# Norm sums taken with the tokens on the partitions in a two-pass hybrid diffusion layer

## The chip, the cores and the metric

The kernel runs on one core of one Trainium2 chip. The metric is the device time of one execution in microseconds (us). Engines are called as in the profile: PE is TensorE's matmul stream and PEld its weight loads, DVE is VectorE, ACT ScalarE, POOL GpSimd, SP SyncE, whose queue issues the weight loads from memory. A line such as L731 is a line of the kernel before.

## The reference, cut to what matters

One trunk layer is computed for 128 prompt tokens and 256 sample tokens, 384 in all, each 2048 wide. Six RMS norms stand in it, one ahead of each of the three blocks and one behind each:

```python
def rmsnorm(x, g):
    x32 = x.astype(jnp.float32)
    y = x32 * lax.rsqrt(jnp.mean(x32 * x32, axis=-1, keepdims=True) + EPS)
    return (y * g.astype(jnp.float32)).astype(x.dtype)
...
    h = adaln_in(x, g[0], sh(0), sh(1))
    x = x + 0.5 * sh(2) * rmsnorm(swiglu(h, p['w_gate'][0], p['w_up'][0], p['w_down'][0]), g[1])
    h = adaln_in(x, g[2], sh(3), sh(4))
    mix, new_ml, new_ssm = hybrid_mixer(h, p, ml_state, ssm_state, n_seg)
    x = x + sh(5) * rmsnorm(mix, g[3])
    h = adaln_in(x, g[4], sh(6), sh(7))
    x = x + 0.5 * sh(8) * rmsnorm(swiglu(h, p['w_gate'][1], p['w_up'][1], p['w_down'][1]), g[5])
```

`adaln_in` is a norm with scale and shift. `sh` are modulation rows, nine per pass, products of a condition vector with a large matrix. The mixer is an mLSTM group beside a Mamba-2 group.

## The kernel before

Activations lie transposed: the width on the partitions, in `KT` = 16 tiles of 128, the `TOK` = 384 tokens along the free axis. `xT` is the residual, `y` what a block gives. Weights come as 512 KB pieces from SP's queue into eight buffers `w_raw`; ACT rounds a piece to `w_hi` (L1136), POOL takes the rest as `w_lo` (L2157), and PE multiplies each tile three times (L671 to L673). A piece holds 24 such products. Three pieces are prepared ahead of PE. The parts run in this order: modulation units from `w_ada` (the first 16 on PE, L697, with their columns turned by L720), first FFN in loops of 512 hidden columns with a tail of eight down pieces, gates and convolution, the mixer in numbered slots, second FFN, output. Every engine has its program written out by hand, so its order is fixed; semaphores tie the engines.

The six norms are called x0, y1, x1, y2, x2 and y3. An x norm stands ahead of a block, a y norm behind one. Each goes as follows:

- ACT squares one tile at a time into two buffers `sq` (L1143). A buffer is free again when the sum of its tile has run.
- PE adds over the partitions with a product of an all-ones 128x128 matrix and a 128x384 tile (`square_sum`, L731). The result stands on all 128 partitions in one PSUM bank. For y norms the first 12 tiles are added by DVE (L1560) into `sq_acc`, and PE sums that (`added_sum`, L742) and then the last four tiles. For x1 and x2 PE sums all sixteen tiles, as `xT` is updated tile by tile. For x0 POOL adds all tiles and PE sums once. A product in f32 is two records in the profile.
- ACT takes the square root of the whole 128x384 (`root`, L1148), DVE its reciprocal into another bank, `ROOT_BANK` (`inverse_root`, L1500).
- DVE scales each tile by that. In a y norm these are L1545, and POOL (L2170) and DVE (L1541) add the tiles into `xT`, odd tiles on DVE. In an x norm they are L1508; ACT (L1155, L1161), POOL (L2164) and DVE (L1517) then make `xn_hi` and `xn_lo`, and PE begins the next block when the first four tiles are there.

At y1 and x1, and again at y2 and x2, the whole chain of a y norm, the update of `xT` and an x norm follow each other with no block product for PE in between. x0 stands among the modulation units at the start. y3 is followed by the update, PE's output transposes (L1118) and the stores.

The tables of ACT's functions are loaded by an instruction of their own where a function is not among those loaded. Three such loads stand at L1148: at x0, y1 and y3.

Of the kernel before, what the change touches and what calls it, by code (L numbers as in the profile page):

```python
# [17 lines left out]
ALU = mybir.AluOpType  # L18
ACT = mybir.ActivationFunctionType
# [3 lines left out]
P = 128  # L23
D = 2048
KT = D // P
TOK_P, TOK_S = 128, 256
TOK = TOK_P + TOK_S
NCH = TOK // P
# [154 lines left out]
def first_tile(v, q, late=0):  # L183


    g = U * v + q - late - U - 1
    return g // 2 if g >= 0 and g % 2 == 0 and g // 2 < KT else None
# [92 lines left out]
def at(const, i, per):  # L280

    return const if i is None else i * per + const
# [11 lines left out]
class Tally:  # L294
# [5 lines left out]
    def link(self, ins):  # L300

        ins.then_inc(self.sem, 1)
        self.n += 1
        self.eng.wait_ge(self.sem, self.n)


def hybrid_step(nc, A):
    with ExitStack() as ctx:
        def sb(name, shape, dt=F32):
            return ctx.enter_context(nc.sbuf_tensor(name, shape, dt))  # L310

        def sem(name):
            return ctx.enter_context(nc.semaphore(name))
# [13 lines left out]
        idn = sb("idn", [P, P])  # L327
        ones = sb("ones", [P, P])
# [8 lines left out]
        eps = sb("eps", [P, 1])  # L337
# [2 lines left out]
        dbc = sb("dbc", [P, P])  # L340
        small = sb("small", [P, 32])
        stats = sb("stats", [P, NCH, 6])
        AM = sb("AM", [P, 43 * 256])
        AX = xT[:, :, :].rearrange("p k t -> p (k t)")
        PS = ctx.enter_context(nc.psum_tensor("banks", [P, 8, 512], F32))
# [2 lines left out]
        def am(kb, n):  # L348
            return AM[:, int(kb * 256):int(kb * 256) + n]

        def ax(kb, n):
            return AX[:, int(kb * 256):int(kb * 256) + n]
# [3 lines left out]


        sq = am(16, 2 * TOK).rearrange("p (s t) -> p s t", s=2)
        std = am(19, TOK)
        xt = am(20.5, 4 * TOK).rearrange("p (s t) -> p s t", s=4)  # L360

        sg = am(27, 2 * TOK).rearrange("p (s t) -> p s t", s=2)
# [1 line left out]
        sq_acc = hidf[:, 0, :]  # L364
# [36 lines left out]
        def head_set(v):  # L401
            qT = v[:, 0:2 * TOK].rearrange("p (s t) -> p s t", s=2)
            kT = v[:, 2 * TOK:4 * TOK].rearrange("p (s t) -> p s t", s=2)
            ktok = v[:, 4 * TOK:6 * TOK].rearrange("p (c n) -> p c n", c=NCH)
            va = v[:, 6 * TOK:6 * TOK + NCH * VW].rearrange("p (c n) -> p c n", c=NCH)
            return qT, kT, ktok, va
        HS_N = 6 * TOK + NCH * VW
        hset = [head_set(am(0, HS_N)), head_set(ax(0, HS_N))]
        vT = AM[:, HS_N:HS_N + 2 * TOK].rearrange("p (s t) -> p s t", s=2)
        ex_all = am(21.125, 2 * TOK).rearrange("p (d t) -> p d t", d=2)  # L410
# [27 lines left out]
        sq_added_pool = sem("sq_added_pool")  # L438

        sq_ready, sq_added, ss_mm, std_ready, xt_done = sem("sq_ready"), sem("sq_added"), sem("ss_mm"), sem("std_ready"), sem("xt_done")  # L440
        hn_ready, xn_hi_ready, xn_lo_even, xn_lo_odd = sem("hn_ready"), sem("xn_hi_ready"), sem("xn_lo_even"), sem("xn_lo_odd")
        silu_ready, hid_ready = sem("silu_ready"), sem("hid_ready")
        hid_hi_ready, hid_lo_ready = sem("hid_hi_ready"), sem("hid_lo_ready")
# [30 lines left out]
        def wait_pe(eng, p, i=None, per=0):  # L474

            eng.wait_ge(pe_piece, of_piece(N_PE, p, i, per))
# [46 lines left out]
        SQ_ORDER = list(SQ)  # L523
# [10 lines left out]
        def step_of(n, part, i):  # L534

            pieces = ffn_pieces(n, part)
            return 0 if i is None else len(pieces), [(P_PART[n][part] + j, *piece) for j, piece in enumerate(pieces)]

        def tail_of(n):
            return (TAIL1, TAIL2)[n]  # L540
# [13 lines left out]
        ROOT_BANK = psum[5]  # L554

        def sum_bank(name):

            return psum[4 if name == "y2" else 0]
# [28 lines left out]
        with nc.Block() as block:  # L587
# [79 lines left out]
            def _(pe):  # L667
# [45 lines left out]
                def ada_columns(unit, i=None, each=0):  # L713
# [7 lines left out]
                                         start=True, stop=True)  # L721
                    last.then_inc(ada_cols, 1)

                def square_sum(name, k):

                    base, count = SQ[name]
                    pe.wait_ge(sq_ready, base + k + 1)
                    if k == 0 and base:

                        pe.wait_ge(std_ready, SQ_ORDER.index(name))  # L730
                    pe.matmul(sum_bank(name)[:, 0:TOK], ones[:, :], sq[:, (base + k) % 2, :], start=(k == 0),  # L731
                              stop=(k == KT - 1)).then_inc(ss_mm, 1)

                def added_sum(name):

                    base, count = SQ[name]
                    last = KT if name == "x0" else SUMMED
                    pe.wait_ge(*SQ_USED[base + last - 1])
                    if base:

                        pe.wait_ge(std_ready, SQ_ORDER.index(name))
                    pe.matmul(sum_bank(name)[:, 0:TOK], ones[:, :], sq_acc, start=True, stop=(last == KT)).then_inc(ss_mm, 1)  # L742
                    for k in range(last, KT):
                        square_sum(name, k)


                pe.wait_ge(const_ready, 1)
# [10 lines left out]
                for v in range(ADA_FIRST):  # L758
                    for q in range(U):
# [10 lines left out]
                        t = first_tile(v, q)  # L770
# [7 lines left out]
                        for c in range(NCH):  # L778
                            last = pe.transpose(psum[2 + t % 2][:, P * c:P * c + P], x_tok[:, c, P * t:P * t + P], idn[:, :])
# [69 lines left out]
                ffn(0)  # L849
                for k in range(KT):  # L850
                    square_sum("x1", k)


                def conv_transposes(n):
# [218 lines left out]
                for j in range(len(SLOTS)):  # L1073
                    mix_piece(j)
                    for kind, *of in TASKS.get(j, ()):
# [26 lines left out]
                        elif kind == "out":  # L1102
                            head_out(*of)
                added_sum("y2")
                for k in range(KT):
                    square_sum("x2", k)
                ffn(1)

                for kk in range(KT // 4):
                    wait_x(pe, 2, 4 * kk + 2)  # L1110
                    wait_x(pe, 2, 4 * kk + 3)
                    for c in range(NCH):
# [4 lines left out]
                        for j in range(4):  # L1117
                            last = pe.transpose(psum[2 + n % 2][:, P * j:P * j + P], xT[:, 4 * kk + j, P * c:P * c + P], idn[:, :])  # L1118
# [4 lines left out]
            def _(act):  # L1123
                def split(p, i=None, per=0):

                    p = ahead(p)
                    if p is not None:
                        make_hi(p, i, per)
# [16 lines left out]
                def root(name, width):  # L1145

                    act.wait_ge(ss_mm, SUM_AT[name])
                    act.activation(std[:, :], sum_bank(name)[:, 0:TOK], ACT.Sqrt, bias=eps[:, 0:1], scale=1.0 / width).then_inc(std_ready, 1)  # L1148

                def hi_of(stage, tiles=range(KT)):  # L1150

# [12 lines left out]
                def ffn(n):  # L1164
                    def posts(it, s, kind, p_end, i, per):

                        for f in range(2):
                            m = 4 * (FFN_IT * n + it) + 2 * s + f
                            if kind == "g":
                                if f == 0:  # L1170
                                    wait_pe(act, p_end, i, per)
                                if m >= 2:

                                    act.wait_ge(hid_ready, at(m - 1, i, 4))
                                act.activation(sg[:, f, :], psum[f][:, 0:TOK], ACT.Silu).then_inc(silu_ready, 1)
                            else:
                                act.wait_ge(hid_ready, at(m + 1, i, 4))
                                act.activation(hid_hi[:, 2 * s + f, :], hidf[:, f, :], ACT.Copy).then_inc(hid_hi_ready, 1)  # L1178

                    def step(part, it0, i):  # L1180
                        per, pieces = step_of(n, part, i)
                        for p, kind, s, q in pieces:
                            if kind not in "ab":
                                split(p, i, per)
                            if kind in "gu" and q == U - 1:
                                posts(it0, s, kind, p, i, per)

                    for part, it0, times in FFN_PARTS[n]:
                        if times == 1:
                            step(part, it0, None)  # L1190
                        else:
                            with act.Fori(0, times) as i:
                                step(part, it0, i)
                    name = "y3" if n else "y1"
                    added = KT * (FFN_IT * (n + 1) - 1) + (KT if n else 0)
                    for j in range(DOWN):
                        split(tail_of(n) + j)
                        for k in (2 * j, 2 * j + 1):

                            act.wait_ge(y_done, added + k + 1)  # L1200
                            square(name, k, y[:, k, :])
                    root(name, D)


# [31 lines left out]
                for v in range(ADA_FIRST):  # L1236
                    for q in range(U):
                        t = first_tile(v, q)
# [178 lines left out]
                for j, (kind, t, q, u, first, last) in enumerate(SLOTS):  # L1417
# [42 lines left out]
                    if last and kind in "FB":  # L1460
                        base = 2 * OUT_DONE.index(t)
# [10 lines left out]
                for n in range(1, NCH * (KT // 4), 2):  # L1472
                    kk, c = divmod(n, NCH)
# [5 lines left out]
            def _(dve):  # L1479
                own = Tally(dve, dve_step)  # L1480
                link = own.link
# [15 lines left out]
                def inverse_root(name):  # L1497

                    dve.wait_ge(std_ready, SQ_ORDER.index(name) + 1)
                    link(dve.reciprocal(ROOT_BANK[:, 0:TOK], std[:, :]))  # L1500

                def scaled(stage, k):

# [169 lines left out]
                for bank in range(2):  # L1673
                    last = dve.memset(psum[6 + bank][:, :], 0.0)
# [463 lines left out]
                for n in range(0, NCH * (KT // 4), 2):  # L2138
                    kk, c = divmod(n, NCH)
# [218 lines left out]
```

## Time and profile before

| | us |
|---|---|
| median of 3 runs (lowest, highest) | 3206.73 (3204.51, 3207.51) |
| profiled execution, its own time | 3204.82 |
| span of its profile | 3202.9 |

| engine | busy us | share of the span |
|---|---|---|
| PE | 3078.1 | 96% |
| PEld | 2957.6 | 92% |
| POOL | 1837.7 | 57% |
| DVE | 1366.0 | 43% |
| ACT | 983.1 | 31% |

The granted clock of TensorE was 0.977 on average. A stretch in which it is 1.00 runs at 2.4 GHz, one at 0.50 at 1.2 GHz. The profile is one execution; its time lies 1.91 us under the median of the runs. In the timeline equal instructions in a row are merged into one line, with their count; a time in brackets is what the engine waited before, and for whom.

### The profile page before, as it was taken

The numbers are of one execution on the slowest core, as the hardware profiler recorded it, in microseconds if no ns is written. First come the engines' busy times: TensorE is split into PE (matmuls) and PEld (weight loads), VectorE is DVE, ScalarE is ACT, GpSimd is POOL, SyncE is SP. The second block draws the span as 40 slices with busy tenths as digits, with TensorE's granted clock in tenths as the row PEclk, the third lists the DMA queues.
The fourth block names the chain that finished last, engine by engine and source line by source line (L and its number), as shares of the span: only waits on it lengthen the run. The fifth ranks groups of instructions, "written<-read, shape, count | busy, mean of one in ns | idle before, by whom it ended". The sixth has DMA issues, their size and how long they took to land.

```text
span 3202.9 us, 50063 instructions
## 1 busy us (share of the span) xinstructions
PE 3078.1 (96%) x18189; PEld 2957.6 (92%) x18189; DVE 1366.0 (43%) x3074; ACT 983.1 (31%) x1227; POOL 1837.7 (57%) x911
## 2 busy tenths in 40 slices
PE   6799999999999999799999999799999999999996
PEld 2499999999999999699999999699999999999996
DVE  0336665566556665585753353413343111110015
ACT  2232222222222223434432233432222222223222
POOL 2366556655566555446865445566555665666663
PEclk7799999999999999899999999899999999999998
DMA  9967666665656565345444545145554544434441
GB/s 335 296 209 225 196 196 196 223 199 190 210 196 225 196 196 177 124 133 161 139 135 119 124 110 165 60 127 183 170 177 138 164 125 126 129 124 125 127 127 40
DMA packets 537316, 530.13 MB, mean 166 GB/s; under 512 B 25115, under 2 KB 534531, under 8 KB 536579
## 3 DMA queue, kind: packets, MB, share of 16 engines
q1 hardware_dynamic: 505376, 507.57, 50.2%
q10 hardware_dynamic: 31843, 21.25, 2.4%
q8 instruction: 63, 1.03, 0.1%
q14 instruction: 34, 0.28, 0.0%
HBM read 517.02 MB, written 9.64 MB: 164 GB/s over the span
## 4 chain that ended last, share of the span: by engine, by line
POOL 39%; issue 28%; PE 26%; DVE 4%; DMA 2%; ACT 2%; POOLq 1%; ACTq 0%; DVEq 0%
POOL w_lo L2157 36%; PE banks L671 7%; PE banks L673 7%; PE banks L672 7%; POOL hid_lo L2177 1%; PE banks L731 1%; DMA AM<-in_w_in_dram 1%; DMA w_raw<-in_w_ada_dram 1%; DVE HB L1875 1%; PE banks L697 1%; DVE banks L1500 0%; PE banks L955 0%; PE banks L1040 0%; PE banks L1060 0%; ACT AM L1155 0%
## 5 line engine op out<-in xcount | busy, mean ns | idle before, releaser
L2157 POOL TENSOR_TENSOR w_lo<-w_raw,w_hi 128x1024 fp32r<-128x1024 f32 x668 | 1597.9, 2398 | 1096.9 <-ACT w_hi L1136 1096.7
L671 PE MATMUL banks<-xn_hi,w_hi 128*128 128x384 f32 x3936 | 1342.7, 341 | 29.2 <-DVE xn_lo L1517 18.4
L673 PE MATMUL banks<-xn_hi,w_lo 128*128 128x384 f32 x3936 | 1321.7, 336 | 0.0
L672 PE MATMUL banks<-xn_lo,w_hi 128*128 128x384 f32 x3936 | 1321.5, 336 | 0.0
L1136 ACT ACTIVATE w_hi<-w_raw 128x1024 fp32r<-128x1024 f32 x668 | 705.5, 1059 | 1521.1 <-PE banks L673 907.1
L671 PEld LDWEIGHTS banks<-xn_hi,w_hi 128*128 128x128 f32 x3936 | 743.9, 189 | 51.2 <-issue 37.1
L672 PEld LDWEIGHTS banks<-xn_lo,w_hi 128*128 128x128 f32 x3936 | 743.9, 189 | 3.6 <-issue 2.9
L673 PEld LDWEIGHTS banks<-xn_hi,w_lo 128*128 128x128 f32 x3936 | 743.3, 189 | 0.0
L1586 DVE SCALAR_TENSOR_TENSOR banks<-w_raw,cT,banks 128x256 f32<-128x256 f32 x1372 | 550.6, 481 | 0.3
L671 PE MATMUL banks<-hid_hi,w_hi 128*128 128x384 f32 x1408 | 474.0, 337 | 6.6 <-POOL hid_lo L2177 6.6
L673 PE MATMUL banks<-hid_hi,w_lo 128*128 128x384 f32 x1408 | 471.1, 335 | 0.0
L672 PE MATMUL banks<-hid_lo,w_hi 128*128 128x384 f32 x1408 | 471.1, 335 | 0.0
L1616 DVE TENSOR_TENSOR y<-y,banks 128x384 f32<-128x384 f32 x352 | 179.2, 550 | 546.5 <-PE banks L673 539.7
L1627 DVE TENSOR_TENSOR AM<-AM,banks 128x384 f32<-128x384 f32 x88 | 44.8, 550 | 631.9 <-PE banks L673 631.9
L671 PEld LDWEIGHTS banks<-hid_hi,w_hi 128*128 128x128 f32 x1408 | 264.9, 188 | 10.3 <-issue 10.3
L672 PEld LDWEIGHTS banks<-hid_lo,w_hi 128*128 128x128 f32 x1408 | 264.9, 188 | 0.0
L673 PEld LDWEIGHTS banks<-hid_hi,w_lo 128*128 128x128 f32 x1408 | 264.8, 188 | 0.0
L2177 POOL TENSOR_TENSOR hid_lo<-AM,hid_hi 128x384 fp32r<-128x384 f32 x88 | 87.5, 1015 | 65.2 <-ACT hid_hi L1178 65.2
L1875 DVE SCALAR_TENSOR_TENSOR HB<-HB,AM,maskneg 128x128 f32<-128x128 f32 x96 | 79.7, 897 | 18.2 <-DMA HB<-row_wait 18.1
L1178 ACT ACTIVATE hid_hi<-AM 128x384 fp32r<-128x384 f32 x88 | 43.5, 525 | 136.1 <-DVE AM L1627 136.1
L1600 DVE TENSOR_TENSOR modT<-banks,vecT 128x4 f32 (+1 forms) x72 | 11.5, 160 | 168.8 <-PE banks L717 107.8
L697 PE MATMUL banks<-w_raw,cT 128*2 128x256 f32 x736 | 65.4, 475 | 11.9 <-DMA w_raw<-in_w_ada_dram 10.9
(235 smaller groups left out, 1353.2 us busy)
## 6 DMA issues: line engine op xcount, KB each, us to landing
w_raw<-in_w_ada_dram SPq DMA_DIRECT2D x288, 512.0 KB, 5.1
w_raw<-in_ffn_w_gate_dram SPq DMA_DIRECT2D x176, 512.0 KB, 3.8
w_raw<-in_ffn_w_up_dram SPq DMA_DIRECT2D x176, 512.0 KB, 3.7
w_raw<-in_ffn_w_down_dram SPq DMA_DIRECT2D x176, 512.0 KB, 3.6
w_raw<-in_w_in_dram SPq DMA_DIRECT2D x104, 512.0 KB, 3.7
w_raw<-in_w_out_dram SPq DMA_DIRECT2D x32, 512.0 KB, 3.6
HB<-row_wait ACTq DMA_DIRECT2D x12, 512.0 KB, 5.0
x_wait<-xT ACTq DMA_DIRECT2D x1, 3072.0 KB, 9.6
```

What stands on the lines that cost most here:

```text
L671: pe.matmul(out, wh, hi, start=start, stop=False)
L672: pe.matmul(out, wh, lo, start=False, stop=False)
L673: return pe.matmul(out, w_lo[:, w, off:off + P], hi, start=False, stop=stop)
L697: last = pe.matmul(ada_bank(unit)[32 * k:32 * k + 2, 0:PC], cT[:, PK * q + k, :], w_raw[:, p % NR, k * PC:k * PC + PC], start=(q == 0), st ...
L1136: act.activation(w_hi[:, slot(p), :], w_raw[:, p % NR, :], ACT.Copy).then_inc(w_hi_ready, 1)
L1178: act.activation(hid_hi[:, 2 * s + f, :], hidf[:, f, :], ACT.Copy).then_inc(hid_hi_ready, 1)
L1586: ins = dve.scalar_tensor_tensor(out=dst, in0=w, scalar=c, in1=acc, op0=ALU.mult, op1=ALU.add)
L1616: dve.tensor_tensor(y[:, t, :], y[:, t, :], psum[(4 if j % 2 else 2) + f][:, 0:TOK], ALU.add).then_inc(y_done, 1)
L1627: dve.tensor_tensor(hidf[:, f, :], sg[:, f, :], psum[2 + f][:, 0:TOK], ALU.mult).then_inc(hid_ready, 1)
L1875: last = dve.scalar_tensor_tensor(out=seg[:, n % 2, h, :], in0=seg[:, n % 2, h, :], scalar=cols[:, C_Q, c, r0 + h:r0 + h + 1], in1=maskneg ...
L2157: pool.tensor_tensor(w_lo[:, slot(p), :], w_raw[:, p % NR, :], w_hi[:, slot(p), :].bitcast(F32), ALU.subtract).then_inc(w_lo_ready, 1)
L2177: pool.tensor_tensor(hid_lo[:, 2 * s + f, :], hidf[:, f, :], hid_hi[:, 2 * s + f, :].bitcast(F32), ALU.subtract).then_inc(hid_lo_ready, 1)
```

## The change

Four things are changed, for all six norms.

- The sum: the squared tile is now the stationary operand, in three blocks of 128 tokens, and the moving operand is one column of ones. Three products with one column each replace one with 384, and the sums stand with the tokens on the partitions, as 128x3.
- Root and reciprocal: on 128x3 values in a new tile `tok_std`.
- Back to rows: DVE multiplies the identity by the three columns into `diag` (128x384, where the roots were), PE multiplies all-ones by `diag` into `ROOT_BANK`, and DVE waits for that product.
- In both FFNs ACT takes a square root of `eps` ahead of the tail, into a spare column.

```diff
+        tok_std = sb("tok_std", [P, 2 * NCH + 2])
...
-        std = am(19, TOK)
+        diag = am(19, TOK).rearrange("p (c t) -> p c t", c=NCH)
...
+                def token_sums(name, squares, start, stop):
+
+                    for c in range(NCH):
+                        last = pe.matmul(sum_bank(name)[:, c:c + 1], squares[:, P * c:P * c + P], ones[:, 0:1], start=start and c == 0,
+                                         stop=stop and c == NCH - 1)
+                    last.then_inc(ss_mm, 1)
+
+                def root_rows(name):
+
+                    pe.wait_ge(diag_ready, SQ_ORDER.index(name) + 1)
+                    pe.matmul(ROOT_BANK[:, 0:TOK], ones[:, :], diag[:, :, :].rearrange("p c t -> p (c t)"), start=True, stop=True).then_inc(root_spread, 1)
...
-                    pe.matmul(sum_bank(name)[:, 0:TOK], ones[:, :], sq[:, (base + k) % 2, :], start=(k == 0),
-                              stop=(k == KT - 1)).then_inc(ss_mm, 1)
+                    token_sums(name, sq[:, (base + k) % 2, :], k == 0, k == KT - 1)
...
-                    pe.matmul(sum_bank(name)[:, 0:TOK], ones[:, :], sq_acc, start=True, stop=(last == KT)).then_inc(ss_mm, 1)
+                    token_sums(name, sq_acc, True, last == KT)
                     for k in range(last, KT):
                         square_sum(name, k)
+                    root_rows(name)
...
                 for k in range(KT):
                     square_sum("x1", k)
+                root_rows("x1")
...
-                    act.activation(std[:, :], sum_bank(name)[:, 0:TOK], ACT.Sqrt, bias=eps[:, 0:1], scale=1.0 / width).then_inc(std_ready, 1)
+                    act.activation(tok_std[:, 0:NCH], sum_bank(name)[:, 0:NCH], ACT.Sqrt, bias=eps[:, 0:1], scale=1.0 / width).then_inc(std_ready, 1)
...
+                    act.activation(tok_std[:, 2 * NCH:2 * NCH + 1], eps[:, 0:1], ACT.Sqrt)
                     for j in range(DOWN):
                         split(tail_of(n) + j)
...
-                    link(dve.reciprocal(ROOT_BANK[:, 0:TOK], std[:, :]))
+                    link(dve.reciprocal(tok_std[:, NCH:2 * NCH], tok_std[:, 0:NCH]))
+                    dve.tensor_tensor(diag[:, :, :], idn[:, :].unsqueeze(1).broadcast_to((P, NCH, P)),
+                                      tok_std[:, NCH:2 * NCH].unsqueeze(2).broadcast_to((P, NCH, P)), ALU.mult).then_inc(diag_ready, 1)
+                    dve.wait_ge(root_spread, SQ_ORDER.index(name) + 1)
```

The calls for x2 are as those for x1.

## Rows read from the trace of the kernel before

**Rows 1.** The page's first part: busy us, share of the span, instructions.

```profile
PE 3078.1 (96%) x18189; PEld 2957.6 (92%) x18189; DVE 1366.0 (43%) x3074; ACT 983.1 (31%) x1227; POOL 1837.7 (57%) x911
```

**Rows 2.** Timeline of norm y1: start us, us, engine, line [idle before, releaser].

```profile
1278.50 0.81 PE L742 MATMUL banks<-AM,ones 128*128 128x384 f32 x2
1279.14 3.04 PE L731 MATMUL banks<-AM,ones 128*128 128x384 f32 x8
1281.23 1.28 ACT L1148 ACT_TABLE_LOAD   x1
1282.53 0.58 ACT L1148 ACTIVATE AM<-banks,eps 128x384 f32<-128x384 f32 x1
1283.21 2.56 DVE L1500 RECIPROCAL banks<-AM 128x384 f32<-128x384 f32 x1 [3.39 <-ACT AM L1148]
```

**Rows 3.** Timeline of norm x1 and of PE's restart behind it.

```profile
1299.61 0.59 DVE L1541 TENSOR_TENSOR xT<-xT,y 128x384 f32<-128x384 f32 x1
...
1303.34 0.58 ACT L1148 ACTIVATE AM<-banks,eps 128x384 f32<-128x384 f32 x1 [1.00 <-PE banks L731]
...
1306.62 2.69 DVE L1508 SCALAR_TENSOR_TENSOR AM<-xT,coefA,banks 128x128 f32<-128x128 f32 x8
...
1312.47 0.66 PE L671 MATMUL banks<-xn_hi,w_hi 128*128 128x384 f32 x1 [9.17 <-DVE xn_lo L1517]
```

**Rows 4.** Chain of waits, 1278 to 1330 us: start us, us, what (two records a sum).

```profile
1288.22 7.14 PE banks L731 x12
1295.40 1.56 PE banks L731 x4
```

**Rows 5.** Stretches: us, busy of PE, PEld, DVE, ACT, POOL, PEclk, DMA share, GB/s.

```profile
1284.00:1288.00 4.00, 0.00 (x0) 0.00 (x0) 3.96 (x8) 0.35 (x1) 1.07 (x2) 0.94 0.30 105
...
1290.00:1292.00 2.00, 2.00 (x4) 0.80 (x4) 2.00 (x7) 1.02 (x2) 1.48 (x2) 0.50 0.00 0
...
1294.00:1296.00 2.00, 1.97 (x6) 0.66 (x4) 2.00 (x7) 1.38 (x3) 1.48 (x2) 0.92 0.00 0
...
1308.00:1312.00 4.00, 0.00 (x0) 0.00 (x0) 3.83 (x13) 3.94 (x11) 2.00 (x2) 0.50 0.00 0
```

**Rows 6.** Timeline of L720's products (stationary 128x128, two moving columns), two short windows.

```profile
86.95 0.57 PE L720 MATMUL banks<-sel,ada_row 128*128 128x2 f32 x2
...
87.17 0.57 PE L720 MATMUL banks<-sel,ada_row 128*128 128x2 f32 x2
...
97.91 0.61 PE L720 MATMUL banks<-sel,ada_row 128*128 128x2 f32 x4 [1.36 <-DVE ada_row L1567]
```

**Rows 7.** Two stretches of the start, as in Rows 5, and L720 within the first.

```profile
44.90:48.30 3.40, 3.40 (x23) 1.66 (x24) 0.00 (x0) 2.33 (x5) 2.97 (x4) 0.50 1.10 347
48.30:51.80 3.50, 3.50 (x23) 1.43 (x23) 0.59 (x2) 1.01 (x2) 2.03 (x3) 0.50 1.11 349
...
47.47 1.01 PE L720 MATMUL banks<-sel,ada_row 128*128 128x2 f32 x4
```

**Rows 8.** Nearest rows to what is added: groups, instructions of a line, timeline.

```profile
L1392 ACT ACTIVATE small<-small,eps 128x3 f32<-128x3 f32 x4 | 1.2, 297 | 15.5 <-DVE small L2043 15.5
...
L2047 DVE RECIPROCAL small<-small 128x3 f32<-128x3 f32 x4 | 0.7, 168 | 0.4 <-ACT small L1392 0.4
...
L1541 DVE TENSOR_TENSOR xT<-xT,y x24: 546/548/597, 1287.8 to 3190.2; 128x384 f32<-128x384 f32 x24
...
L1885 DVE TENSOR_TENSOR HB<-HB x12: 679/691/694, 1482.3 to 1628.4; 128x512 f32<-128x512 f32 x12
...
77.42 1.65 PE L742 MATMUL banks<-AM,ones 128*128 128x384 f32 x2
```

**Rows 9.** Stretches behind the sums of norm y3, as in Rows 5.

```profile
3173.00:3175.00 2.00, 0.00 (x0) 0.00 (x0) 1.17 (x1) 0.72 (x2) 0.00 (x0) 1.00 0.02 4
3175.20:3178.00 2.80, 0.00 (x0) 0.00 (x0) 2.76 (x7) 0.00 (x0) 0.76 (x1) 0.50 0.00 0
```

**Rows 10.** One stretch of the start behind norm x0, as in Rows 5.

```profile
89.00:90.00 1.00, 1.00 (x16) 0.34 (x12) 0.42 (x2) 0.97 (x3) 0.00 (x0) 0.50 0.49 150
```

More of the change, by code:

```diff
@@ L440, in hybrid_step @@
         sq_ready, sq_added, ss_mm, std_ready, xt_done = sem("sq_ready"), sem("sq_added"), sem("ss_mm"), sem("std_ready"), sem("xt_done")
+        diag_ready, root_spread = sem("diag_ready"), sem("root_spread")
         hn_ready, xn_hi_ready, xn_lo_even, xn_lo_odd = sem("hn_ready"), sem("xn_hi_ready"), sem("xn_lo_even"), sem("xn_lo_odd")
@@ L1106, in _ @@
                     square_sum("x2", k)
+                root_rows("x2")
                 ffn(1)
```

## The prediction, made before the changed kernel was run

> **What bounds the kernel now.** I read the page first. PE is busy for 96% of the span [rows 1], so almost nothing can be won in the block products; what the change touches lies in the gaps between them, where PE has no block product. I therefore read the timeline of each norm, then the chain of waits over the same stretch, then the stretches with their granted clock, and last the nearest rows for each operation that is new.
>
> Around y1 and x1 (from 1278 to 1312 us), and again around y2 and x2, the chain runs through the norms alone, so each microsecond there is one of the end. The reader is to see three things. First, from the start of the root to the first scaled tile 3.28 us pass (1303.34 to 1306.62) [rows 3]: 0.58 root, 0.1 to DVE, 2.56 reciprocal, 0.04 [rows 2]. The other five norms show the same distance. Second, in y1 the sums end at 1279.14 + 3.04 = 1282.18, but the root starts at 1282.53, 0.02 after the end of the table load [rows 2]; so the load costs 0.3 us there, not 1.28, as the last sum hides the rest. y3 is alike. Third, and this decides: x1's sixteen sums are bound by PE while its clock is at half. The clock is at 0.50 when they begin at 1288.22; the first six take 7.14 us, some 1.2 to 1.3 each [rows 4, 5]. Then it rises, near 1294.3 (0.92 on average from 1294 to 1296) [rows 5], and two sums take 1.56 [rows 4]. PE catches up with DVE's updates, the last of which ends at 1300.20, and the root follows at 1303.34 [rows 3]. x2 repeats this.
>
> **The sums.** Removed is a product with 384 moving columns, added are three with one column and a new 128x128 stationary operand each: six records in f32. Their nearest row is L720, with 128x128 stationary and two moving columns. At half clock its records start 0.22 apart (86.95, 87.17); a pair takes 0.57, so one lasts 0.35 [rows 6]. Six are 6 x 0.22 = 1.32 us a tile, against 1.2 to 1.3 for the old sum. At full clock four records take 0.61, about 0.11 apart [rows 6]: 0.67 a tile, where the old one took about 0.65 (0.81 with its tail for two records) [rows 2]. So at equal clock the sums cost what they did: the weight load takes the place of the columns. I put the difference at zero, between -0.1 (a shorter last tail) and +0.6 (0.04 on each of 16 tiles) for an x norm.
>
> **The clock under them.** PE's activity changes in kind. The old sums raised the clock after six us of work. Would the new ones? The trace has no long run of such small products. It has one stretch of the start where PE is busy without a gap, 3.40 of 3.40 us, and of which four L720 records fill 1.01; the clock was 0.50, and still 0.50 in the 3.5 us behind it [rows 7]. The old sums of x1, busy for as long with 384 columns each, did raise it [rows 5]. That is no proof, but the nearest row, and I take it: the clock stays at half through the sums of x1 and x2. Then x1 needs 16 x 1.28 = 20.5 to 16 x 1.32 = 21.1 us and about 0.2 for the end, from 1288.22 to between 1308.9 and 1309.5; I take 1309.0 for 1303.3, or +5.7. PE paces them all the while, since DVE has its last tile done at 1300.20. x2 is the same: +5.7.
>
> **Root, reciprocal and spread.** Added: a root on 128x3, 0.30; 0.10 to DVE as now; a reciprocal on 128x3, 0.17, and 0.03 behind it; the product with the identity on 128x384, between 0.55 (tensor by tensor of this size) and 0.69 (a third more elements with one operand broadcast), taken as 0.56 [rows 8]; 0.06 to PE; the spread; 0.05 to DVE. The spread is one product of the old sum's shape. At half clock such a one, by itself, took 1.65 [rows 8]; at full clock 0.81 for its two records and some 0.15 for its first load [rows 2]. Sum: 0.30 + 0.10 + 0.17 + 0.03 + 0.56 + 0.06 + 1.65 + 0.05 = 2.92 at half clock, 2.23 at full. Against 3.28 this wins 0.36 or 1.05 a norm. Which? In x1 and x2 half, by the part above. In y1, y2 and y3 the last product with many columns is now a block product, and the spread comes some 4.8 us after it. After the old y3 the clock fell about 2.3 us behind the last sum (1.00 up to 3175, 0.50 from 3175.2) [rows 9], after y1 about 5 us (0.94 from 1284 to 1288) [rows 5]. 4.8 lies at the late end, so I take half clock: -0.36 for each y norm, with -1.05 the other end; if the clock falls before the last sum ends, up to +0.6 comes on top.
>
> What is queued behind the new waits: on PE, behind the wait for `diag`, stand the next norm's squares or the next block's products, which need the scaled tiles anyway; on DVE, behind the wait for the spread, stands the scaling, which needs it.
>
> **The early table load.** It stands on ACT ahead of the tail's first `w_hi`, and delays that by 1.28 + about 0.2 us. Three pieces are prepared ahead, each 24 products of PE; so it is covered. It wins the 0.3 us found above in y1 and y3, nothing in y2, where no load stands. The Trainium skill, "ScalarE: Activation LUTs", section "What ACT_TABLE_LOAD costs", puts 1.38 us of draining on top of a load of 1.28. By that the root would have started 1.4 later and the gain would be 1.4 larger at two norms, 2.8 off the sum; here the root followed the load by 0.02 [rows 2], so the row is used.
>
> **x0.** Same edits, -0.36 to -1.05 on DVE's chain, but the start is paced by memory at about 349 GB/s [rows 7]. Only a dip behind x0 (150 GB/s from 89 to 90) [rows 10] can take the gain in: between 0 and -1.0, taken as -0.3. PE's wait for `diag` there delays two modulation pieces by 2 us, covered by the loads already in flight.
>
> **Sum.** x1 and x2: 2 x (5.7 - 0.36) = +10.7. y1 and y3: 2 x (-0.30 - 0.36) = -1.3. y2: -0.4. x0: -0.3. Together +8.7, of which I keep 8.6. The profiled execution took 3204.82, so 3213.4 on its basis; the median lies 1.9 above it, and 3206.73 + 8.6 = 3215.3 is forecast. Behind the x norms PE restarts at half clock as before (0.50 from 1308 to 1312, first product 1312.47) [rows 3, 5]; when it rises can move each restart by about 1 us either way.
>
> **Rivals.** (a) The small products do raise the clock, some six us into x1 and x2 as the old ones did. Then the 5.7 us are gone, all spreads run at full clock, and the sum is 2 x (-0.1 - 1.05) + 2 x (-0.3 - 1.05) - 1.05 - 0.3 = -6.3: 3200.4, faster. It decides within the first six us of x1. The Trainium skill, "TensorE: Matmul & The Clock Gate", Part 1, says that the clock follows how busy PE has been; by that an unbroken run of records would raise it. Against it stands the busy stretch that did not [rows 7]. (b) It rises in one of the two norms, or late in both: half of the loss, +8.6 - 5.7 - 0.7 = +2.2, 3208.9, no difference that counts. (c) The clock falls early in all y norms and sums end at half clock there: +8.6 + 3 x 0.6 = +10.4, 3217.1, inside the range. (d) The early load does not do what it says, as another load comes in between: +0.6, 3215.9.
>
> **Chances and range.** Forecast with (c) and (d): 0.78; (a) 0.12; (b) 0.10. The forecast's own bounds (sums +/- 0.6 twice, spreads down to -0.7 on three y norms, identity product +0.13 on six, restarts +/- 1 twice, runs +/- 1.5) span about 3210 to 3219. To leave out no more than 2 in 10 the range goes down to (b): 3207.5 to 3219.5. A measurement of this kernel can tell about 0.2%, 6.4 us, from no change. Slower by more: most of the 0.78, as 8.6 lies just above 6.4: 0.66. Within: (b), the low part of the forecast and half of (a): 0.27. Faster: the rest of (a), 0.07.
>
> **What would show it.** In the profile after: a granted clock of 0.50 from before x1's first sum to past its spread, the same at x2, and about 20.7 us between x1's first sum and its root, where now there are 15.1 (1288.22 to 1303.34) [rows 3, 4]; root to first scaled tile 2.9 us there; no table load right ahead of y1's and y3's root. The forecast is wrong if the clock rises within x1's sums, or if records of three such products start closer together than 0.21 us at half clock.

## The result and the profile after

| | before | after |
|---|---|---|
| median of 7 runs (lowest, highest), us | 3206.73 (3202.49, 3207.51) | 3217.00 (3215.27, 3218.69) |
| profiled execution, its own time, us | 3204.82 | 3216.88 |
| span of its profile, us | 3202.9 | 3215.1 |
| mean granted clock over the span | 0.977 | 0.969 |

After over before is 1.0035, with a 95% interval of 1.0026 to 1.0045 (it goes by the means, which lie 11.3 us apart). By the medians the kernel became 10.3 us slower; 8.6 had been forecast, and the range of 3207.5 to 3219.5 holds the 3217.0.

The page's first part of the kernel after (busy us, share of the span, instructions), and its row of granted clock by 40 slices:

```profile
PE 3100.3 (96%) x18393; PEld 2997.2 (93%) x18393; DVE 1357.3 (42%) x3080; ACT 982.0 (31%) x1229; POOL 1838.1 (57%) x911
...
PEclk7899999999999999799999999799999999999998
```

Against [rows 1] PE is busy 22.2 us longer, and DVE 8.7 us less, as its reciprocals shrank. The whole of the loss and more is PE time, though PE's columns became fewer. Where it lies is read in the timeline of x1 (start us, us, engine, line, [idle before, releaser]); L729 are the sums, L1164 the root, L1517 the reciprocal, L1518 the product with the identity, L736 the spread, L1528 the first scaled tiles, L673 PE's restart:

```profile
1287.81 20.64 PE L729 MATMUL banks<-ones,AM 128*128 128x1 f32 x96 [2.46 <-ACT AM L1159]
...
1299.18 0.59 DVE L1561 TENSOR_TENSOR xT<-xT,y 128x384 f32<-128x384 f32 x1
...
1308.48 0.26 ACT L1164 ACTIVATE tok_std<-banks,eps 128x3 f32<-128x3 f32 x1 [1.98 <-PE banks L729]
1308.85 0.18 DVE L1517 RECIPROCAL tok_std<-tok_std 128x3 f32<-128x3 f32 x1 [8.97 <-ACT tok_std L1164]
1309.06 0.56 DVE L1518 TENSOR_TENSOR AM<-idn,tok_std 128x384 f32<-128x384 f32 x1
...
1309.67 1.65 PE L736 MATMUL banks<-AM,ones 128*128 128x384 f32 x2 [1.23 <-DVE AM L1518]
1311.36 0.74 DVE L1528 SCALAR_TENSOR_TENSOR AM<-xT,coefA,banks 128x128 f32<-128x128 f32 x2 [1.74 <-PE banks L736]
...
1317.21 0.66 PE L673 MATMUL banks<-xn_hi,w_hi 128*128 128x384 f32 x1 [5.89 <-DVE xn_lo L1537]
```

The sums take 20.64 us without a gap, 0.215 a record. DVE has its last tile added at 1299.18 + 0.59 = 1299.77 and then idles 8.97 us; before, the root came 3.1 us behind that add [rows 3], now 8.7. So PE alone paces x1. The granted clock stands in the view by stretches (us, busy of PE, PEld, DVE, ACT, POOL, PEclk, DMA share, GB/s):

```profile
1288.00:1294.00 6.00, 6.00 (x29) 6.00 (x30) 6.00 (x18) 2.54 (x5) 4.43 (x4) 0.50 0.00 0
1294.00:1301.00 7.00, 7.00 (x34) 7.00 (x35) 5.84 (x17) 2.75 (x6) 3.79 (x4) 0.50 0.01 2
1301.00:1308.00 7.00, 7.00 (x34) 7.00 (x34) 0.00 (x0) 2.48 (x5) 0.00 (x0) 0.50 0.00 1
1308.40:1311.40 3.00, 1.69 (x3) 0.50 (x2) 0.78 (x3) 0.26 (x1) 0.00 (x0) 0.50 0.00 0
```

PE and PEld are busy for 20 us on end, and the clock is 0.50, 1.2 GHz, throughout. Before, it rose within these sums [rows 5]. x2 repeats it: first sum at 2032.38, root at 2053.06. By steps, after minus before in the profiled executions:

| step | us |
|---|---|
| start and x0 | -0.5 |
| y1: sums +0.40, table -0.31, root to first scaled tile -0.01 | +0.1 |
| x1: sums +5.56, root to first scaled tile -0.41 | +5.2 |
| x1's restart to the end of the mixer's products | -1.7 |
| y2: sums +0.79, root to first scaled tile -0.40 | +0.4 |
| x2: sums +5.59, root to first scaled tile -0.41 | +5.2 |
| x2's restart to the end of the second FFN's products | +3.9 |
| y3: sums -0.12, table -0.31, root to first scaled tile -0.40 | -0.8 |
| update, output, stores | +0.6 |

Unrounded, these add up to 12.2, the difference of the spans. The six norms hold 9.5 of it. The two long stretches between them, with +2.2 together, hold the same products in both kernels; the last section says what is seen there.

### The profile page after: what moved, and what is told of

Read it like the earlier page. It is cut to its first block, busy times and chain, and to the rows that moved or that the text cites. A ratio compares the mean times of both kernels' runs of the same rounds, so it can differ in the third digit from the quotient of the medians.

```text
span 3215.1 us, 50479 instructions
## 1 busy us (share of the span) xinstructions
PE 3100.3 (96%) x18393; PEld 2997.2 (93%) x18393; DVE 1357.3 (42%) x3080; ACT 982.0 (31%) x1229; POOL 1838.1 (57%) x911
## 4 chain that ended last, share of the span: by engine, by line
POOL 38%; issue 28%; PE 26%; DVE 4%; DMA 2%; ACT 1%; POOLq 1%; ACTq 0%; DVEq 0%
POOL w_lo L2177 35%; PE banks L673 7%; PE banks L674 7%; PE banks L675 7%; PE banks L729 2%; POOL hid_lo L2197 1%; DVE HB L1895 1%; DMA AM<-in_w_in_dram 1%; PE banks L699 1%; DMA w_raw<-in_w_ada_dram 1%; PE banks L1055 0%; PE banks L1075 0%; ACT AM L1171 0%; DVE y L1565 0%; DVE AM L1833 0%
## 5 line engine op out<-in xcount | busy, mean ns | idle before, releaser
L673 PE MATMUL banks<-xn_hi,w_hi 128*128 128x384 f32 x3936 | 1341.5, 341 | 24.5 <-DVE xn_lo L1537 11.9
L673 PEld LDWEIGHTS banks<-xn_hi,w_hi 128*128 128x128 f32 x3936 | 742.8, 189 | 47.6 <-issue 32.4
L673 PE MATMUL banks<-hid_hi,w_hi 128*128 128x384 f32 x1408 | 475.2, 338 | 6.6 <-POOL hid_lo L2197 6.6
L673 PEld LDWEIGHTS banks<-hid_hi,w_hi 128*128 128x128 f32 x1408 | 265.7, 189 | 10.3 <-issue 10.3
```

The costliest lines, as they stand in the source:

```text
L673: pe.matmul(out, wh, hi, start=start, stop=False)
```

## The experiments

The theory (A) was the prediction's: PE's clock stays at half in x1 and x2 because each product moves one column, and this is the whole loss. The rivals put it on the products' number and weight loads at any clock (B), or on the chain of root, `diag` and spread and on the y norms (C). The first four kernels shared one chip and 28 runs of the kernel before there, median 3205.22; the last two another chip, with 21 runs, median 3205.49.

**Wide ones in all norms.** Same products, same stationary operands, same number, but 128 columns of ones move instead of one, so that each sum comes out 128 times:

```diff
-  last = pe.matmul(sum_bank(name)[:, c:c + 1], squares[:, P * c:P * c + P], ones[:, 0:1], ...
+  last = pe.matmul(sum_bank(name)[:, P * c:P * c + P], squares[:, P * c:P * c + P], ones[:, :], ...
-  act.activation(tok_std[:, 0:NCH], sum_bank(name)[:, 0:NCH], ACT.Sqrt, ...
+  act.activation(tok_std[:, 0:NCH], sum_bank(name)[:, 0:TOK:P], ACT.Sqrt, ...
```

> The changed kernel with one edit: the moving operand of the token sums is 128 columns of ones instead of one, so that the same weight loads and the same number of products move 128 columns each; the root reads every 128th column. Theory A (the loss is the clock under x1's and x2's sums): the granted clock rises some 6 us into x1 and x2, first sum to root takes about 15.1 us instead of 20.7, the spreads behind them run at full clock (chain from root to first scaled tile 2.2 us instead of 2.9). Total 3217.0 - 2 x 5.5 - 2 x 0.7, and up to 2 more in the y norms: 3202 to 3205. Rival B (the loss is the products and weight loads themselves): first sum to root stays at 20.7 and the total at 3217, or above if the columns add to the loads.

Measured: 3198.02 (3196.28 to 3204.03, 11 runs), 0.9982 of before (0.9973 to 0.9991). The 128-fold columns made it 7.2 us faster than before, where the change as it stands made it 10.3 slower: 17.5 us lie between the two, each against the kernel before on its chip, and 18.9 between their spans. The ratio goes by the means; by them the gain is 5.9 us and the distance to the kernel after 17, as four of the 11 runs lie at 3202 to 3204 and the rest at 3196 to 3199. This kernel beats both. Its timeline of x1:

```profile
1286.72 14.23 PE L729 MATMUL banks<-ones,AM 128*128 128x128 f32 x96 [2.46 <-ACT AM L1159]
...
1300.99 0.26 ACT L1164 ACTIVATE tok_std<-banks,eps 128x3 f32<-128x3 f32 x1 [1.03 <-PE banks L729]
...
1302.17 0.91 PE L736 MATMUL banks<-AM,ones 128*128 128x384 f32 x2 [1.22 <-DVE AM L1518]
1303.13 1.00 DVE L1528 SCALAR_TENSOR_TENSOR AM<-xT,coefA,banks 128x128 f32<-128x128 f32 x3 [1.01 <-PE banks L736]
```

And its stretches, columns as above:

```profile
1287.00:1290.40 3.40, 3.40 (x18) 3.40 (x18) 3.40 (x11) 1.41 (x3) 2.37 (x3) 0.50 0.00 0
1290.50:1294.00 3.50, 3.49 (x29) 3.11 (x28) 3.50 (x11) 2.15 (x5) 2.47 (x3) 1.00 0.02 5
1294.00:1298.00 4.00, 3.99 (x31) 3.42 (x30) 4.00 (x12) 2.73 (x6) 2.96 (x3) 1.00 0.00 0
```

The same 96 records take 14.23 us instead of 20.64. While the clock is at half they start 0.21 us apart (15 of them from 1287.10 to 1290.09), just as the one-column ones do (0.21, from 1287.81 on); the difference is that here it rises to 1.00, 2.4 GHz, at 1290.4, after 3.7 us of these sums. Number and weight loads are the same in both kernels, so rival B falls. The Trainium skill, "TensorE: Matmul & The Clock Gate", Part 1, has the clock follow how busy PE has been. By busy time this trace does not agree: PE and PEld were as busy in the kernel after, 7.00 of 7.00 us, and the clock stayed at 0.50. The measurement decides; what differs between the two is the moving columns of a product.

The theory expected 3202 to 3205, and the kernel came 4 us below the low end; 1.5 of that is the chip, where the kernel before has 3205.22 and not 3206.73. Against the kernel after, from first sum to first scaled tile, x1 and x2 each win 7.1 (23.55 to 16.41), y1 1.05, y2 1.43 and y3 0.52, together 17.3 of the 18.9. The x norms had been put at 6.2 each (5.5 and 0.7), the y norms at up to 2 in all; they gave 3.0, as the clock now holds through the y norms too: their spreads run at full clock, 0.91 us instead of 1.65.

**Wide ones in x1 and x2 alone.** `n` is 128 for x1 and x2 and 1 for the rest:

```diff
+  n = P if name in ("x1", "x2") else 1
...
+  last = pe.matmul(sum_bank(name)[:, P * c:P * c + n], squares[:, P * c:P * c + P], ones[:, 0:n], ...
```

> The changed kernel with 128 columns of ones in x1 and x2 alone; x0 and the y norms keep one column. It parts e1's gain over the changed kernel (19.0) between x and y norms. Theory A (the loss is in x1 and x2): 2 x (5.6 + 0.7) = 12.6 off 3217.0: 3204.4, with y2's sums at 4.5 us and the y spreads at 1.65. From the other side, e1's 3198.0 plus the y norms' part of the clock (0.4 + 0.7 at y1, 0.8 + 0.7 at y2, 0.7 at y3 = 3.3): 3201.3. Between 3201 and 3205. Rival C (the y norms carry half of it): 3208 or more.

Measured: 3201.72 (3199.93 to 3202.81, 11 runs), 0.9988 of before (0.9979 to 0.9997). The timeline shows y1's spread of old width and x1's sums:

```profile
1283.47 1.65 PE L737 MATMUL banks<-AM,ones 128*128 128x384 f32 x2 [1.61 <-DVE AM L1519]
...
1287.57 14.86 PE L730 MATMUL banks<-ones,AM 128*128 128x128 f32 x96 [2.46 <-ACT AM L1160]
...
1302.47 0.26 ACT L1165 ACTIVATE tok_std<-banks,eps 128x3 f32<-128x3 f32 x1 [1.02 <-PE banks L730]
```

It is 3.8 us faster than before: the columns of two norms are worth 14.1 of the 17.5 us. In y1 the spread is back at 1.65. So the loss sits in x1's and x2's sums, as the theory says. The expected 4.5 us for y2's sums did not come: they took 3.60, as the clock stayed at 1.00 until 2022.8, behind them. Against the first experiment this kernel lacks 3.4 us by the medians, 1.7 by the means, each against the kernel before on its own chip, and the two intervals overlap; no run compares them side by side. In the traces, from first sum to first scaled tile, the y norms account for 1.1 us and x1 and x2 for 0.7 (in x1 the clock rose after 4.8 us here and 3.7 there); so what the columns in the y norms are worth is not shown beyond that 1.1.

**x1 and x2 as before, the rest changed.** `BY_TOKEN` holds the norms that keep the change; the others, here x1 and x2, get the old product, root and reciprocal back:

```diff
+  if name not in BY_TOKEN:
+      pe.matmul(sum_bank(name)[:, 0:TOK], ones[:, :], squares, start=start, stop=stop).then_inc(ss_mm, 1)
+      return
...
+      act.activation(std[:, :], sum_bank(name)[:, 0:TOK], ACT.Sqrt, ...)
...
+      link(dve.reciprocal(ROOT_BANK[:, 0:TOK], std[:, :]))
```

> The changed kernel with x1 and x2 as before the change (one product with 384 columns a tile, root and reciprocal on 128x384); x0 and the y norms changed. Theory A: x1 and x2 give back 2 x (5.6 - 0.4), 3206.6, level with the kernel before within 2 us. Rival C (the loss comes from new waits around the spread in all norms): each norm carries a sixth, so two of them give back 3 to 4, about 3213.

Measured: 3204.22 (3202.84 to 3206.03, 11 runs), 0.9996 of before (0.9987 to 1.0005). Its view by stretches:

```profile
1287.70:1294.00 6.30, 6.27 (x12) 3.05 (x12) 6.30 (x20) 2.98 (x6) 4.65 (x4) 0.62 0.00 0
1294.50:1301.00 6.50, 6.39 (x18) 2.39 (x17) 5.20 (x15) 4.26 (x9) 3.68 (x3) 1.00 0.00 0
```

With 384 columns moving in x1 and x2 the clock rises and the loss is gone: 1.0 us under before, and no difference by the interval. What is left here (x0, the y norms, the early table) doesn't carry it, so rival C falls.

**y1, y2 and y3 as before, the x norms changed.** The same edit with the names of the y norms.

> The other half: y1, y2 and y3 as before the change, x0, x1 and x2 changed, the early root kept. Theory A: the loss stays, since it lies in x1 and x2: 3217 +/- 2; y2's sums last 3.7 us again instead of 4.5. Rival C (a like share in each norm): 3 to 5 less, about 3212.

Measured: 3216.91 (3215.30 to 3218.22, 6 runs), 1.0033 of before (1.0021 to 1.0046). The loss is all there, with the clock at 0.50 through x1:

```profile
1288.00:1294.00 6.00, 6.00 (x30) 6.00 (x29) 6.00 (x18) 2.17 (x5) 4.13 (x4) 0.50 0.00 0
1294.00:1301.00 7.00, 7.00 (x35) 7.00 (x34) 5.48 (x16) 3.12 (x6) 3.75 (x3) 0.50 0.01 2
1301.00:1308.00 7.00, 7.00 (x34) 7.00 (x33) 0.00 (x0) 2.11 (x5) 0.00 (x0) 0.50 0.00 1
```

The ratio is that of the whole change, 1.0035, within either interval, so as the change stands the y norms' part is worth nothing that shows: what their shorter chains win, their slower sums and y1's missing gain take back (table above: the three, without the early table, come to +0.3). That table is one execution's. The same narrow y sums took 3.60, 3.60 and 4.45 us in the kernel with x1 and x2 as before, and 3.60 in all three with wide ones in x1 and x2, against 4.13, 4.51 and 3.60 in the kernel after; so which y norm meets an early fall of the clock differs from trace to trace.

**The early table load alone**, added to the kernel before:

```diff
+  spare = sb("spare", [P, 2])
...
+  act.activation(spare[:, 0:1], eps[:, 0:1], ACT.Sqrt)
   for j in range(DOWN):
```

> The kernel before with the early root alone. The trace of before lets it win 0.3 us at y1 and at y3 (root right behind the last sum, at 0.04 instead of 0.35), so -0.6: 3206.1, same within the measurement; nothing else moves, as three weight pieces are ready ahead. The drain that the Trainium skill (ScalarE: Activation LUTs, What ACT_TABLE_LOAD costs) adds to a load would make it 3.4, so about 3203.3.

Measured: 3204.46 (3202.66 to 3206.56, 11 runs), 0.9996 of before (0.9987 to 1.0005). The chain of waits (start us, us, what) has the load gone from y1:

```profile
1280.70 1.57 PE banks L732 x4
1282.27 0.02 issue
1282.29 0.59 ACT AM L1149
```

The last sum ends at 1282.26 and the root starts 0.03 later; before it was 0.35 [rows 2]. y3 has the same (3172.50 and 3172.54). That is the forecast 0.3 a norm, 0.6 in all; the median differs by 0.8, within the noise of these runs. The new load itself stands in the tail (1241.73) and PE's waits there are those of before: 3.5 us for `hid_lo` ahead of y3 in both. The Trainium skill, "ScalarE: Activation LUTs", section "What ACT_TABLE_LOAD costs", has a drain of 1.38 us beside each load. The trace does not agree for this place: in the kernel before, the load starts at 1281.23, 0.01 us behind ACT's last square (1280.05 + 1.17), the root starts 0.02 behind the load [rows 2], and taking the load away won 0.32 us.

This kernel's x norms are the old ones, yet from first sum to root they took 14.3 and 14.1 us, where the kernel before has 15.1 twice: the clock rose after 3.8 and 2.9 us, and not after 6.1. With x1 and x2 as before it was 14.8 and 15.1. So an old x norm varies by up to 1 us with the moment at which the clock rises.

**Filler behind x1 and x2.** On top of the first experiment, 24 products of ones and identity, into a bank that nobody reads, behind the spreads of x1 and x2, so that PE's clock is up when the next block starts:

```diff
+  def keep_busy(count):
+      for _ in range(count):
+          pe.matmul(psum[4][:, 0:P], ones[:, :], idn[:, :], start=True, stop=True)
...
   root_rows("x1")
+  keep_busy(24)
```

> e1 (128 columns of ones) with 24 products added on PE behind the spread of x1 and of x2, ones against the identity, 128 columns, into a bank that nobody reads; about 24 x 0.214 = 5.1 us at full clock, in the 5.85 us in which PE waits for the first tiles of the next block. They compute nothing. Theory A (what the narrow sums cost is clock, and a restart at half clock costs in the same way): the clock stays at 1.00 over the restart, where e1 has 0.50 for some 5 us; half of that comes back twice, so 2 x 2.5 off e1's 3198.0: 3193. Rival B (the restart is paced by the tiles of the next block or by the weight pieces, not by the clock): 3198, or above where the filling products end too late and hold up the first product.

Measured: 3198.61 (3195.90 to 3200.47, 11 runs), 0.9976 of before (0.9967 to 0.9985), within the noise the same as without the filler. It kept the clock up, as was meant. Two views of the filler's kernel, timeline and stretches:

```profile
1303.76 5.52 PE L741 MATMUL banks<-idn,ones 128*128 128x128 f32 x48
1309.82 0.41 PE L673 MATMUL banks<-xn_hi,w_hi 128*128 128x384 f32 x1 [0.54 <-DVE xn_lo L1544]
```

```profile
1309.00:1316.00 7.00, 6.46 (x39) 6.30 (x38) 7.00 (x23) 6.88 (x19) 3.30 (x5) 1.00 0.01 2
```

Without it, x1's restart ran at half:

```profile
1309.00:1314.20 5.20, 5.20 (x16) 5.20 (x17) 5.20 (x17) 5.14 (x15) 3.03 (x3) 0.50 0.00 0
```

With it the records start 0.17 us apart, without it 0.32. But the first pieces are then used up sooner than POOL makes the next `w_lo`. PE's waits for it (us in total, times, longest) in the filler's kernel, from 1302 to 1345 and from 2036 to 2090:

```profile
PE banks L673 <- POOL w_lo L2184: 1.3, 1, 1.3
...
PE banks L673 <- POOL w_lo L2184: 5.7, 1, 5.7
```

Without the filler there was none behind x1, and behind x2:

```profile
PE banks L673 <- POOL w_lo L2177: 3.3, 1, 3.3
```

Behind x2 the clock fell in that wait, too, to 0.50 for 6.8 us from 2062.6 (3.4 us from 2065.2 without the filler). From x1's first scaled tile to y2's first sum it took 712.1 us with the filler and 712.6 without, from x2's to y3's first sum 1123.8 and 1123.4. So the gain is given back: theory A, which expected 3193, falls, and its rival, 3198 with the wait moved to the weight pieces, holds.

## Why the prediction was right

**The clock under the sums** was the step that decided, and it held as written: 0.50 from before x1's first sum past its spread, and again in x2. The forecast took the pitch of L720 at half clock, 0.22 a record [rows 6], for 20.5 to 21.1 us; 20.64 were measured at 0.215. It took +5.7 each and got +5.56 and +5.59. That +5.56 and +5.59 came this close to +5.7 is in part luck: against the 14.3 and 14.1 us that old x norms took in the kernel with the early table alone, the same sums lose 6.4 to 6.6.

The ground for the step was weaker than the step. The busy stretch of the start [rows 7] had been called no proof, only the nearest row; but the next stretch of the same trace shows the clock risen (columns as above):

```profile
51.90:55.20 3.30, 3.30 (x46) 1.62 (x45) 0.54 (x2) 2.03 (x4) 1.26 (x2) 1.00 1.09 350
```

PE had been busy without a gap since 44.83, so there the clock rose after some 7 us of work that had L720's two-column products in it, where x1's old sums had it up after 6.1. The row did not speak against a rise, and no other row that the prediction names did: that the clock would stay at half under one-column products was a guess that came out. What shows it is the trace of the kernel after and the experiment with 128 columns, where the columns alone part the two cases.

Rival (a) named the turning point: had the clock risen, -6.3 was forecast. The kernel with wide ones, where it does rise, gives -7.2. Its two x norms give more than that sum had (from first sum to first scaled tile 2.0 each, forecast 1.15, as the sums themselves became 0.85 shorter than before, no more than old sums vary), its three y norms about as much (3.4 together, forecast 3.75 with the table). Rival (b) didn't occur, both norms stayed at half.

**Root, reciprocal and spread**: 0.26 + 0.11 + 0.18 + 0.03 + 0.56 + 0.05 + 1.65 + 0.04 = 2.88 from root to first scaled tile, forecast 2.92. The gain is 0.40 to 0.41 in four of the five later norms, forecast 0.36. In y1 it is 0.01 (last section). (The prediction gives x0 the same 3.28 us in the kernel before; its tiles began 3.48 behind the root, and no term rests on that.) The choice of half clock for the y norms' spreads was right: 1.65 in all three.

**The y norms' sums** were put at zero with rival (c) for an early fall of the clock at +0.6 each. The fall came early in two of three:

```profile
1281.00:1282.00 1.00, 1.00 (x6) 0.99 (x5) 0.00 (x0) 0.00 (x0) 0.72 (x1) 0.50 0.00 0
```

That is the end of y1's sums in the kernel after, where the kernel before has 1.00 from 1280 to 1282. It cost +0.40 in y1, +0.79 in y2 and nothing in y3: +1.1 for the sum's 0, and rival (c) had +1.8. Two other traces with the same sums show the fall in one y norm or in none (above), so this term is one execution's.

**The early table load** gave 0.31 in y1 and y3, forecast 0.30, and its cover in the tail held. **x0**, with all of the start, gave 0.5 for the forecast 0.3; y1's first sum comes between 1277.6 and 1278.8 in the eight traces, and at 1278.5 and 1278.6 in the two with the old x0, so the 0.5 is not clear of the scatter.

**The sum**: norms and start +9.5 against +8.7 (in y1 +0.35 from the chain, in the y sums +1.1, less in the rest). The restarts and long stretches, allowed for at 1 us twice, gave +2.7 with the output in the profiled execution, which came out at +12.1, 1.8 above the medians' +10.3.

## What to carry to other kernels

Before a product is narrowed on PE, look at the granted clock around it: at half clock a one-column product started no sooner after its neighbour than one with 128 columns (0.21 us a record in both), and a run of them left the clock at half, which cost 6.4 us a norm. Here 128 columns of ones brought the clock up, and were the faster choice although the same sum comes out 128 times; widths between 1 and 128 were not tried. And a gain at a restart is worth only what the pieces prepared ahead can feed: look for the wait that comes next before adding filler.

## What was not expected of the hardware

**A start that came late.** In y1 of the kernel after the chain has 0.43 us in which nothing that the profile shows holds DVE, which is idle all the while; in x1 there is none:

```profile
1282.12 0.27 ACT tok_std L1164
1282.44 0.43 issue
1282.87 0.19 DVE tok_std L1517
...
1308.48 0.27 ACT tok_std L1164
1308.85 0.19 DVE tok_std L1517
```

The kernel with the y norms as before shows it as well, ahead of the old, wide reciprocal (0.43, from 1281.99), and has a second one in x2, ahead of the narrow reciprocal (0.40, from 2052.61), where the kernel after has none. The kernel before and the one with the early table alone do not show it in y1 (0.04 in both). So it goes with the program and not with the operation. Its cause is open; no run was made for it.

**Half-clock stretches among the block products.** The long stretches differ by some us between kernels whose work there is the same. At the wait for `hid_lo` ahead of y3, 3.5 us in both, the kernel after falls to half for 6.7 us and the kernel before does not; the two rows of after, and then that of before:

```profile
3141.00:3144.50 3.50, 1.13 (x7) 0.81 (x5) 1.02 (x2) 1.57 (x3) 1.51 (x3) 1.00 0.00 0
3144.60:3151.30 6.70, 5.70 (x18) 5.73 (x19) 0.00 (x0) 1.75 (x3) 3.23 (x2) 0.50 0.00 0
```

```profile
3132.60:3139.00 6.40, 3.24 (x19) 3.27 (x20) 0.90 (x2) 1.93 (x3) 4.30 (x3) 1.00 0.01 3
```

The reverse is seen in the mixer, where before has a dip near 1489 that after lacks (-1.7 us). The seven traces without filler agree on what such dips cost. From x1's first scaled tile to y2's first sum it takes 711.1 us in the three without a dip between 1485 and 1489 (after, y norms as before, early table alone) and 712.5 to 712.9 in the four with one, 3.4 us long. From x2's first scaled tile to y3's first sum the time goes with two dips, one some 25 us behind x2's sums and one at the tail ahead of y3:

| time at half clock in the two dips, us | x2's first scaled tile to y3's first sum, us |
|---|---|
| 3.4 and 0 (before; x1 and x2 as before) | 1121.8 |
| 3.4 and 3.4 (wide ones in all norms; in x1 and x2 alone) | 1123.4 |
| 6.8 and 6.8 (after; y norms as before; early table alone) | 1125.3 to 1125.7 |

The kernel with the early table alone has the old norms and the longest dips, and its median is 0.8 us under before; its shorter x norms and the mixer's missing dip won in that trace what these dips cost. So the +3.9 and -1.7 of the table of steps go with the dips, and the new norms are not needed for them. The early table stands in every kernel with a dip at the tail, and in one without; alone it cost nothing in the median, so I don't count them to the change. Which wait brings a dip is not settled by these runs.
